# Splitting the first 34 weight blocks of a two-layer transformer kernel on GpSimd instead of ScalarE and VectorE

## The diff under test

For blocks 1 to 34 both parts of the split move to GpSimd, which walks through them in a loop of its own: it waits for the load, writes `ring_hi` as the block times a column of ones (repeated along the row), and writes `ring_lo` as the difference. Block 0 stays on ScalarE and VectorE, as do the blocks from 35 on, whose semaphores are counted anew from there. The calls of `dense` for blocks 1 to 34 are gone from the programs of ScalarE and VectorE.

```diff
             def ready(n, it=0, per=0):
-                if n == 0:
-                    pe.wait_ge(w_split, 1)
+                if n < B_FFN:
+                    pe.wait_ge(w_split, it * per + (n + 1))
                 elif n < B_U:
-                    pe.wait_ge(dense_lo, it * per + n)
+                    pe.wait_ge(dense_lo, it * per + (n - B_FFN + 1))
                 elif n < B_S:
-                    pe.wait_ge(w_split, it * per + (n - B_U + 2))
+                    pe.wait_ge(w_split, it * per + (n - B_U + B_FFN + 1))
...
@@ scalar
                 A(XS[k][0], xr(k), ACT.Copy, scale=pp("attn_pre", k)).then_inc(hi_ready, 1)
-            dense(1)
-            dense(2)
             for k in range(KD):
                 norm_square(0, k, xr)
             norm_root(0)
-            for n in range(3, N_FOX):
-                dense(n)
...
             A(z, z, ACT.Ln, bias=1.0).then_inc(fc_ln, 1)
-            for n in range(N_FOX, N_FOX + 4):
-                dense(n)
...
             def rw_prepare(u):
-                if u < N_RW:
-                    dense(N_FOX + 4 + u)
...
-            dense(B_WOUT + 4)
-            dense(B_WOUT + 5)
             for k in range(KD):
-                if k == 2:
-                    dense(B_WOUT + 6)
                 if k == 4:
-                    dense(B_WOUT + 7)
                     dense(B_FFN)
                     dense(B_FFN + 1)
...
@@ gpsimd
-            def remainder(r, n, lo_done):
-
-                pool.wait_ge(dense_hi, n)
+            one = cst[:, CCOL["ones"][0]:CCOL["ones"][0] + 1].to_broadcast([P, D])
+
+            def split(r, n, it, hi_done, lo_done, first=0):
+
+                pool.wait_ge(loaded[r], it * 16 + 16)
+                pool.tensor_tensor(ring_hi[:, r, :], ring[:, r, :], one, ALU.mult).then_inc(hi_done, 1)
+                pool.wait_ge(hi_done, n + 1)
+                if first:
+                    pool.wait_ge(lo_done, first)
                 pool.tensor_tensor(ring_lo[:, r, :], ring[:, r, :], ring_hi[:, r, :].bitcast(F32), ALU.subtract
                                    ).then_inc(lo_done, 1)
 
+            pool.wait_ge(in_cst, 16)
+            def remainder(r, n, lo_done):
+
+                pool.wait_ge(dense_hi, n - B_FFN + 1)
+                pool.tensor_tensor(ring_lo[:, r, :], ring[:, r, :], ring_hi[:, r, :].bitcast(F32), ALU.subtract
+                                   ).then_inc(lo_done, 1)
+
+            pool.sem_inc(split_hi, 1)
+            for r in range(1, RING):
+                split(r, r, 0, split_hi, w_split, r)
+            with pool.Fori(1, B_FFN // RING) as i:
+                for r in range(RING):
+                    split(r, i * RING + r, i, split_hi, w_split)
+            for n in range(B_FFN // RING * RING, B_FFN):
+                split(n % RING, n, n // RING, split_hi, w_split)
...
@@ vector
-            dense(1)
             ve.wait_ge(in_cst, 16)
             norm_root(0)
-            dense(2)
...
             for n in range(8):
                 normed(n, tile(Q0 + n), bank[n % NBANK])
-                dense(n + 3)
             shift(8, 0)
-            dense(11)
...
             def rw_prepare(u):
...
                     shift(N_FOX + 1 + u, 2 + u)
-                if u < N_RW:
-                    dense(N_FOX + 4 + u)
...
             xs_lo(1, lambda k: tile(ORW + k - 4), KD - 1)
-            for n in range(B_WOUT + 4, B_FFN):
-                dense(n)
```

More of the change, by code:

```diff
@@ L211, in build @@
         w_split = sem("weights_split")
-        dense_hi, dense_lo = sem("dense_hi"), sem("dense_split")
+        split_hi, dense_hi, dense_lo = sem("split_hi"), sem("dense_hi"), sem("dense_split")
         first_hi = sem("first_block_hi")
@@ L1473, in norm_scale @@
                         xs_lo(u, dst, k - 1)
[L1475 to L1479, removed]
             ve.wait_ge(first_hi, 1)
@@ L1557, in _ @@
             shift(N_FOX, 1)
-            dense(N_FOX + 3)
             shift(N_FOX + 1, 2)
@@ L1709, in _, with dense @@
             xs_lo(1, lambda k: tile(ORW + k - 4), KD - 1)
-            for n in range(B_WOUT + 4, B_FFN):
-                dense(n)
+            def dense(n, it=0, per=0):
+                r = n % RING
+                ve.wait_ge(dense_hi, it * per + (n - B_FFN + 1))
+                TTN(ring_lo[:, r, :], ring[:, r, :], ring_hi[:, r, :].bitcast(F32), ALU.subtract).then_inc(dense_lo, 1)
             for b in range(3):
```

## The program it belongs to

```python
def first_block(x, ...):
    u = rmsnorm(h, attn_norm_pre[l])
    proj = u @ w_in[l]                      # 27 column blocks: 13 attention, 14 RWKV
    p_fox, p_rwkv = proj[..., :FOX_COLS], proj[..., FOX_COLS:]
    ...
    o_fox = forgetting_attention(fh(fq), fh(fk), fh(fv), ff, fox_forget_bias[l])
    o_rwkv = rwkv7_time_mix(p_rwkv, shift_mu[l], ...)
    mix = jnp.concatenate([o_fox, o_rwkv], axis=-1) @ w_out[l]      # 8 column blocks
    h = h + rmsnorm(mix, attn_norm_post[l])
    z = rmsnorm(h, ffn_norm_pre[l])
    f = (jax.nn.silu(z @ ffn_w_gate[l]) * (z @ ffn_w_up[l])) @ ffn_w_down[l]
    h = h + rmsnorm(f, ffn_norm_post[l])
```

## The kernel as it stood

| | before |
|---|---|
| median of 3 runs | 3469.04 us (3467.56 to 3469.3) |
| profiled execution, its own time | 3469.3 us |
| profiled span | 3467.5 us |
| TensorE busy | 3352.3 us, 97% |
| VectorE busy | 1904.7 us, 55% |
| ScalarE busy | 1254.1 us, 36% |
| GpSimd busy | 131.6 us, 4% |
| mean granted TensorE clock | 0.984 |

### Its profile

The page is one execution under the profiler, slowest core; times in us unless marked ns, Lnnn a source line. Parts: engine busy times, 40 slices in busy tenths (PEclk is TensorE's granted clock), DMA queues, the critical chain, the costliest instruction groups (busy, mean ns, idle before and its releaser), DMA issues.

```text
span 3467.5 us, 50227 instructions
## 1 busy us (share of the span) xinstructions
PE 3352.3 (97%) x18594; PEld 2723.7 (79%) x18594; DVE 1904.7 (55%) x3709; ACT 1254.1 (36%) x1622; POOL 131.6 (4%) x54
## 2 busy tenths in 40 slices
PE   8998999999799999989999999999999999999998
PEld 6665887887577788878878888888888788888886
DVE  4454446552456533342244999988885444444443
ACT  3333224332355433342242433444443333333332
POOL 0000000000000000000000444100000000000000
PEclk9998999999899999999999999999999999999999
DMA  3110012333222222223323354555556755555542
GB/s 135 61 37 1 4 38 74 96 97 97 79 73 67 73 73 76 76 67 91 97 85 110 119 144 139 166 180 179 180 181 201 230 193 194 194 194 194 194 145 79
DMA packets 146028, 408.31 MB, mean 118 GB/s; under 512 B 11224, under 2 KB 43992, under 8 KB 143584
## 3 DMA queue, kind: packets, MB, share of 16 engines
q1 hardware_dynamic: 73520, 265.85, 25.1%
q10 hardware_dynamic: 72368, 140.68, 11.2%
HBM read 337.28 MB, written 69.21 MB: 117 GB/s over the span
## 4 chain that ended last, share of the span: by engine, by line
PE 85%; DVE 10%; ACT 2%; issue 1%; ACTq 1%; DMA 1%; DVEq 0%; SPq 0%
PE bank L333 23%; PE bank L335 23%; PE bank L334 23%; PE bank L924 2%; PE bank L429 2%; PE bank L922 2%; PE bank L362 1%; ACT arena L965 1%; PE bank L858 1%; PE bank L486 1%; DVE arena L1949 1%; PE bank L341 1%; PE bank L448 1%; DVE arena L1912 1%; DVE arena L1913 1%
## 5 line engine op out<-in xcount | busy, mean ns | idle before, releaser
L333 PE MATMUL bank<-xs,ring_hi 128*128 128x512 f32 x2488 | 995.8, 400 | 37.4 <-DVE xs L1445 11.8
L335 PE MATMUL bank<-xs,ring_lo 128*128 128x512 f32 x2488 | 973.8, 391 | 0.0
L334 PE MATMUL bank<-xs,ring_hi 128*128 128x512 f32 x2488 | 973.2, 391 | 0.0
L965 ACT ACTIVATE ring_hi<-ring 128x1024 fp32r<-128x1024 f32 x503 | 531.6, 1059 | 659.5 <-DMA ring<-weights 429.8
L965 ACT ACTIVATE arena<-bank 128x512 f32<-128x512 f32 (+4 forms) x584 | 392.4, 705 | 1016.7 <-PE bank L335 726.4
L1479 DVE TENSOR_TENSOR ring_lo<-ring,ring_hi 128x1024 fp32r<-128x1024 f32 x246 | 299.9, 1224 | 558.0 <-ACT ring_hi L965 556.9
L333 PEld LDWEIGHTS bank<-xs,ring_hi 128*128 128x128 f32 x2488 | 469.8, 189 | 146.6 <-issue 25.1
L335 PEld LDWEIGHTS bank<-xs,ring_lo 128*128 128x128 f32 x2488 | 469.7, 189 | 101.4
L334 PEld LDWEIGHTS bank<-xs,ring_hi 128*128 128x128 f32 x2488 | 470.3, 189 | 99.6 <-issue 5.3
L1962 DVE TENSOR_TENSOR ring_lo<-ring,ring_hi 128x1024 fp32r<-128x1024 f32 x206 | 252.3, 1225 | 384.1 <-ACT ring_hi L965 383.9
L333 PE MATMUL bank<-gw,ring_hi 128*128 128x512 f32 x1024 | 398.5, 389 | 0.7 <-ACT arena L965 0.7
(11 more groups left out here) (279 smaller groups left out, 3448.5 us busy)
## 6 DMA issues: line engine op xcount, KB each, us to landing
ring<-weights SPq DMA_DIRECT2D x503, 512.0 KB, 3.6
hidden<-arena ACTq DMA_DIRECT2D x128, 256.0 KB, 4.1
gates<-arena ACTq DMA_DIRECT2D x16, 2048.0 KB, 6.6
arena<-hidden ACTq DMA_DIRECT2D x16, 2048.0 KB, 10.3
arena<-gates ACTq DMA_DIRECT2D x16, 2048.0 KB, 17.4
xres<-x_t ACTq DMA_DIRECT2D x4, 512.0 KB, 6.1
out_t<-arena SPq DMA_DIRECT2D x4, 512.0 KB, 2.9
arena<-ret_decay ACTq DMA_DIRECT2D x1, 1024.0 KB, 5.8
```

The lines of the kernel that those rows point to most:

```text
L333: pe.matmul(out_, wh, x[0], start=start, stop=False, skip_group_check=True)
L334: pe.matmul(out_, wh, x[1], start=False, stop=False, skip_group_check=True)
L335: return pe.matmul(out_, wl, x[0], start=False, stop=stop, skip_group_check=True)
L965: return act.activation(out_, in_, f, **kw)
```

## Timing with the edit

The kernel now needs 0.65% more time.

| | before | after |
|---|---|---|
| median | 3469.3 us (3467.56 to 3473.31, 7 runs) | 3493.86 us (3479.96 to 3498.06, 7 runs) |
| ratio to before | | 1.0065, 95% interval 1.0052 to 1.0079 |
| profiled span | 3467.5 us | 3497.0 us |
| TensorE busy | 3352.3 us | 3373.8 us |
| GpSimd busy | 131.6 us | 286.6 us |

What follows compares the result with a forecast made beforehand. TensorE was taken to set the pace at about 5.45 us a block. Gains of 1.9 us at the first norm and 0.56 us at block 2 summed to about -2.5 us: 3466.5 us, range 3461 to 3484.

Steps and rivals of the forecast that it cites:

- let ScalarE and VectorE get free at no price: Blocks 1 to 34: ScalarE (1.06 us a block) and VectorE (1.23 us) lose work beside TensorE, freeing engines, hardly time.
- sharing with VectorE: GpSimd's splits: sharing, or the multiply's repeated operand, might make a block cost 7.5 us on GpSimd.
- Its rival for this case, 3487 us: Up to 115 us, 14 blocks lose 2 us each, less 7 in hand and 2.5 gained; any slowdown had chance 0.25.
- The 0.2 us of semaphores: GpSimd's two operations a block: estimated 0.2 us of semaphores each, giving 5.2 us against TensorE's 5.45 us.
- whether the clock could rise: A gain over 7 us would need a higher clock at 200 to 350 us, which nothing here brings about.
- the later blocks, which share TensorE with the attention, slow enough to be harmless: Blocks after 115 us come about 10 us apart, slow enough even for 7.5 us a block on GpSimd.
- no loss at the output projection: Output projection: TensorE is fed, and its one long wait of 5.0 us is for activations, not weights.
- The gain at the start: After block 0, the first norm's squares no longer stand behind two ScalarE block copies: 1.9 us gained.
- The wait of 0.56 us for block 2: Block 2's remainder stands behind a 3.36 us reciprocal on VectorE, costing TensorE 0.56 us.
- GpSimd's multiply, taken at 2.4 us like its subtract: GpSimd's split: the multiply, which no profile row shows, was taken to cost the subtract's 2.40 us.
- a GpSimd subtract of 4.10 us: GpSimd's rate: its subtract takes 2.40 us beside VectorE's max and index work, 2.70 to 4.10 us at times.

## Looking back

### Why the prediction was wrong

The change was forecast to gain 2.5 us, and the kernel lost 24.6 us. The main cause: **VectorE's operations on SBUF tensors and GpSimd's took turns, and the moved splits made VectorE's short operations late at places that TensorE waits for.** This was shown by giving the kernel before two useless GpSimd operations a block for blocks 1 to 18: it took 3485.8 against 3469.6 us, with VectorE's subtract at 2.76 instead of 1.22 us. With only blocks 1 to 14 on GpSimd, whose splits end at 88 us, before the critical shifts, it took 3464.6 us: no loss at all. And the reverse was run too: with everything left on GpSimd, but held back where VectorE's chains lie, the changed kernel took 3471.2 instead of 3493.9 us.

- **The prediction let ScalarE and VectorE get free at no price, and called that hardly worth time.** This is the step that failed. VectorE lost 34 subtracts of 1.22 us and yet its busy time rose (1904.7 to 1921.3 us), because the two SBUF operations of each of the 15 token shifts grew from 1.4 us to 4.2 us in the mean, beside copies and scalings that were held up too. The shifts of projections 13 and 14 (token shifts whose results ScalarE's gate activations need) ended at 104.6 and 109.9 us, and TensorE idled 3.5 and 2.5 us near 103 to 111 us for those activations. With GpSimd held back at that one place the shifts ended at 97.3 and 102.7 us, and the kernel took 3481.4 us.
- **It named sharing with VectorE, but only as a way for GpSimd to get slow.** It priced the wrong side. GpSimd took 4.3 to 5.2 us a block (median 4.65 us), under TensorE's 5.45 us, and TensorE never waited for it. The queue that counted was VectorE's, where an operation of 0.75 us stands behind one of 2.4 us. Its rival for this case, 3487 us, comes near the measured 3493.9 us only by luck: it went by 7.5 us a block on GpSimd. The 0.2 us of semaphores that it added to each operation were an estimate; between multiply and subtract the trace has 0.08 us.
- **It asked only whether the clock could rise, and put a fall at nothing.** After the 6 us of idling TensorE ran at half clock (0.50, the 1.2 GHz level) from 110 to 130 us, and the low-rank products, which follow the gate activations, took 20.75 us instead of 11.6 us. With fifteen useless matmuls put in ahead of each of the two waits, the clock was 1.00 from 110 to 125 us and the same products took 11.5 us, though they began 4.3 us later and the kernel's time (3490.3 us) can't be told from that of the changed kernel. So 6 us of idling became 16 us by the first attention score.
- **It called the later blocks, which share TensorE with the attention, slow enough to be harmless.** A 2.7 us wait in front of the transposes of the attention's probabilities, seen in the changed kernel and in the three runs that leave all blocks on GpSimd (held back at one place, held back at all places, useless matmuls), goes with a stretch from the first score to the RWKV part's chunk products that is 7 to 10 us longer than before. The mean clock from the head sums of the RWKV keys to the chunk products was 0.78 to 0.80 in those four, 0.83 before. In the two runs that leave GpSimd idle in the attention (extra operations up to block 18 only, or only blocks 1 to 14 split there) the longest such wait was 1.1 us, the clock 0.83, and the stretch 234.2 and 232.7 us against 234.5 us before. So the loss there goes with the splits moved to GpSimd in the attention; that this one wait causes all of it is inferred, as no run took the wait away alone.
- **It saw no loss at the output projection.** The split of block 31 met VectorE's last activations: two operations of 0.69 us took 1.67 and 2.88 us, TensorE waited 2.0 us for them in all and ran at half clock from 516 to 519 us, and 6 us were gone. Of these, 1.6 us had been lost to a lower clock before GpSimd's first operation there began (508.37 us). With GpSimd held back until those activations were written, the stretch from the last head normalisation to the feed-forward root took 91.9 us again instead of 97.9 us.
- **The gain at the start was right in kind and undersized.** Without ScalarE's and VectorE's block copies in front of the first norm, a gain of 2.5 us was forecast; measured were 3.8 us by the last transposes. The norm's sums began at 17.09 us instead of 18.87 us, and since ScalarE was also ahead with the squares they took 7.4 us instead of 9.1 us. The wait of 0.56 us for block 2 went too.
- **GpSimd's multiply, taken at 2.4 us like its subtract, took 1.9 us.** That did no harm to the forecast.

The trace of the kernel before already shows the two engines taking turns. The prediction quoted a GpSimd subtract of 4.10 us that began at 2173.30 us, as a sign of how slow GpSimd may get. These are VectorE's lines around it, in the timeline of the kernel before:

```profile
2168.21 2.29 DVE L1949 TENSOR_TENSOR arena<-arena 128x2048 f32<-128x2048 f32 x1
...
2172.86 2.29 DVE L1947 TENSOR_TENSOR arena<-arena,cst 128x2048 f32<-128x2048 f32 x1
2175.18 4.37 DVE L1949 TENSOR_TENSOR arena<-arena 128x2048 f32<-128x2048 f32 x1
```

The subtract waits for L1947 to end at 2175.15 us, runs 2.3 us and ends at 2177.40 us; L1949, begun at 2175.18 us, waits for that and ends at 2179.55 us, 4.37 us instead of 2.29 us. Read from GpSimd's side alone, this was "up to 4.10 us"; read from VectorE's side, it says that a VectorE operation on two SBUF tensors may come up to 2.4 us late. With that, and with GpSimd busy for 4.3 us or more of every 5.45 us, most shifts had to be expected late.

The Trainium skill has this on the page "SBUF — State Buffer", section "SBUF: two separate sides": VectorE and GpSimd share a port pair as an exclusive lock, held for the whole instruction, and VectorE wants it when it has two SBUF inputs or runs in a two-port mode. The traces agree on both sides of that line for two inputs: operations with two SBUF inputs wait (0.75 to 2.69 us), and those with one of two inputs in PSUM don't (0.69 us in both kernels). A scaling with one SBUF input waits too (0.35 to 2.43 us); the two-port mode would explain that, but no run here shows which mode it ran in.

### What to carry to other kernels

Before work goes to GpSimd, list VectorE's operations that read two SBUF tensors (or copy and scale within SBUF) in the same stretch, and add one whole GpSimd operation to each that TensorE or ScalarE waits for: an idle GpSimd is not a free engine. Where such work must go there, let it start behind a semaphore of the chain that it would meet; that brought the loss down from 24.6 to 2.9 us here. And price a new idle stretch of TensorE by the clock behind it as well as by its own length.

### What the runs showed of the hardware

- A GpSimd multiply of 128x1024 fp32 with one operand repeated along the row took 1.89 us, against 2.35 to 2.40 us for a subtract of two full operands; whether the repeated operand or the operation makes the difference was not tested.
- Short VectorE operations pay as much as long ones: a copy of 64x64 went from 0.19 to 1.86 and 2.39 us, and a scaling of 8x512 from 0.42 to 2.50 us, each behind one GpSimd operation.
- After TensorE had waited 3.5 and 2.5 us within 8 us, the granted clock was 0.50 for 20 us in which it was busy almost throughout, with few and long matmuls (8 in 5 us). In the run with useless matmuls ahead of the waits, the first fifteen took 5.2 us behind a wait of 3.1 us, and the clock was back at 1.00 by their end, before the second fifteen began.
